# One prompt tile ahead of the others through the second output projection, and a quarter of its expert rows summed by VectorE

### Which function is being tuned?

```python
def block(x, mk, mv):
    x = x + merge_groups(ya, yb, yc, yd, out_g, w_out)
    x = x + cross_attend(rmsnorm(x, g1), ca_wq, ca_wo, mk, mv)
    x = x + peer_ffn(rmsnorm(x, g2), peer_wq, keys, u_tab, v_tab)

def peer_ffn(x, wq, keys, u_tab, v_tab):         # 8 heads, 16 rows a head
    q = (x @ wq).reshape(n, 8, 2, 128)
    s = einsum('phcd,hcnd->phcn', q, keys)       # 128 keys in each half
    top_s, top_i = top_k(s, 16)
    cand_s = top_s[..., 0, :, None] + top_s[..., 1, None, :]
    best_s, best_j = top_k(cand_s, 16)           # 16 of 256 pairs
    e_idx = rows named by best_j
    gate = softmax(best_s)
    act = gelu(einsum('pd,phkd->phk', x, u_tab[e_idx]))
    return einsum('phk,phkd->pd', gate * act, v_tab[e_idx])
```

### What does the change do?

The four `ca_wo` blocks are run for tile 1 alone, followed by its norm, its first three heads and their scores. The sample tokens' attention over their memory is cut in two and put around that norm, and its output is turned after the third head; the gathers still wait for that (`dve_cx`, `ys`). Then the four `ca_wo` blocks run for tiles 2 and 0, with the top-k of the second head between them. The norms of tiles 2 and 0 move into the first round. The 32 slots `n % 4 == 3` of tile 1 are multiplied and added by VectorE into the residual `X1`; they need no diagonal matrix and no matmul. The residual enters PSUM in round 8, behind tile 1's products. The loads of the prompt's memory keys and values move behind the first `ca_wq` block, and those of the peer keys ahead of `ca_wo`.

```diff
-    + blocks("ca_wo", "T", "A", range(4)) + blocks("ca_wo", "T", "B", range(2))
-    + blocks("peer_wq", "F", "A", range(1)) + blocks("ca_wo", "T", "B", range(2, 4))
-    + blocks("peer_wq", "F", "A", range(1, 3)) + blocks("peer_wq", "F", "all", range(3, 8))
-    + blocks("peer_wq", "F", "B", range(3))
+    + blocks("ca_wo", "T", "first", range(4)) + blocks("peer_wq", "F", "first", range(3)) + blocks("ca_wo", "T", "rest", range(4))
+    + blocks("peer_wq", "F", "all", range(3, 8)) + blocks("peer_wq", "F", "rest", range(3))
 ...
+ON_VECTOR = {n for n in range(8 * 16) if n % 4 == 3}
 ...
+COLS_OF = {..., "first": (0, P), "rest": (P, N)}
+TILES_OF = {..., "first": (1,), "rest": (2, 0)}
 ...
     ORDER:
-        + [("scross_k", None), ("cross", None), ("scross_v", None)] + [("lin", O_A + i) for i in range(4)]
-        + [("stat", (1, 1)), ("lin", O_B), ("part", 1), ("ahead", (O_B + 1, 3)), ("stat", (1, 2)), ("norm", (1, (1,))),
-           ("lin", O_B + 1), ("norm", (1, (2,)))]
-        + [("lin", HEAD_A[0]), ("score", (0, "A")), ("lin", O_C), ("lin", O_C + 1), ("first", 0), ("stat", (1, 0))]
-        + [("lin", HEAD_A[1]), ("score", (1, "A")), ("lin", HEAD_A[2]), ("score", (2, "A"))]
-        + [("residual", 1), ("norm", (1, (0,))), ("first", 1)]
+        + [("scross_k", None), ("cross", None)] + [("lin", O_A + i) for i in range(4)]
+        + [("stat", (1, 1)), ("scross_v", 0), ("norm", (1, (1,))), ("scross_v", 1), ("lin", HEAD_A[0]), ("score", (0, "A")),
+           ("first", 0), ("lin", HEAD_A[1]), ("score", (1, "A")), ("lin", HEAD_A[2]), ("score", (2, "A")), ("scross_out", None),
+           ("weights", None), ("lin", O_B), ("second", 4), ("lin", O_B + 1), ("second", 4), ("lin", O_B + 2),
+           ("second", 4), ("lin", O_B + 3), ("part", 1), ("second", 4)]
         + [("rounds", it) for it in range(NIT)] + [("finish", 2)])
 ...
     sync:
-        sp.dma_start(MK[:], io["o_memk"]).then_inc(S.sem("mk_in"), 16)
-        sp.dma_start(MV[:], ...).then_inc(S.sem("mv_in"), 16)
         for b in range(23, 28):
 ...
             load_block(Q_A + i)
+            if i == 0:
+                sp.wait_ge(*at("dve_gn", (2, GB)))
+                sp.dma_start(MK[:], io["o_memk"]).then_inc(S.sem("mk_in"), 16)
+                sp.dma_start(MV[:], ...).then_inc(S.sem("mv_in"), 16)
 ...
-        for b in range(O_A, O_A + 3):
-            load_block(b)
-        sp.wait_ge(*at("dve_cx", "ys"))
         sp.dma_start(keys[:], io["keysT"]).then_inc(S.sem("keys_in"), 16)
-        for b in range(O_A + 3, O_C + 2):
+        for b in range(O_A, O_B + 4):
             load_block(b)
 ...
     tensor, rounds(it):
+                if it == HEADS and k == 4:
+                    pe.wait_ge(*at("dve_v", HEADS * TOPK - 1))
+                    residual(1).then_inc(*inc("pe_res", 1))
+                if n not in ON_VECTOR:
+                    weighted(n, t, m)
 ...
+                if it == 0 and k in (4, 5):
+                    norm((1, ((2,), (0,))[k - 4]))
 ...
     scalar and vector, rounds(it):
+                if it == 0 and k in (1, 2):
+                    stat_x((1, (2, 0)[k - 1]))
 ...
     vector, rounds(it):
+                if n - 1 in ON_VECTOR:
+                    accumulate(n - 1)
 ...
+        def accumulate(n):
+            it, k = divmod(n, TOPK)
+            dve.wait_ge(*at("act_wv", n))
+            if n > 3:
+                dve.wait_ge(*now("dve_v"))
+            STT(X1[:, 1, :], row(n)[:, D:], M["wv"][:, it % 2, k:k + 1], X1[:, 1, :], ALU.mult, ALU.add).then_inc(*inc("dve_v", n))
 ...
     gpsimd:
-                pool.wait_ge(*at("pe_v", BEFORE[n]))
+                pool.wait_ge(*at("dve_v" if BEFORE[n] in ON_VECTOR else "pe_v", BEFORE[n]))
```

More of the change, by code:

```diff
@@ L52 @@
     + blocks("ca_wq", "F", "A", range(4)) + blocks("ca_wq", "F", "B", range(4))
-    + blocks("ca_wo", "T", "A", range(4)) + blocks("ca_wo", "T", "B", range(2))
-    + blocks("peer_wq", "F", "A", range(1)) + blocks("ca_wo", "T", "B", range(2, 4))
-    + blocks("peer_wq", "F", "A", range(1, 3)) + blocks("peer_wq", "F", "all", range(3, 8))
-    + blocks("peer_wq", "F", "B", range(3))
-)
-OUT_A, OUT_B, Q_A, Q_B, O_A, O_B, O_C, H_B = 20, 24, 28, 32, 36, 40, 43, 52
-HEAD_A = (42, 45, 46, 47, 48, 49, 50, 51)
+    + blocks("ca_wo", "T", "first", range(4)) + blocks("peer_wq", "F", "first", range(3)) + blocks("ca_wo", "T", "rest", range(4))
+    + blocks("peer_wq", "F", "all", range(3, 8)) + blocks("peer_wq", "F", "rest", range(3))
+)
+OUT_A, OUT_B, Q_A, Q_B, O_A, O_B, H_B = 20, 24, 28, 32, 36, 43, 52
+HEAD_A = (40, 41, 42, 47, 48, 49, 50, 51)
 RING = 3
@@ L65 @@
 DGS = 4
+ON_VECTOR = {n for n in range(8 * 16) if n % 4 == 3}
+ON_TENSOR = [n for n in range(SLOTS) if n not in ON_VECTOR]
+RANK = {n: i for i, n in enumerate(ON_TENSOR)}
 WCOLS = 260
@@ L70 @@
 TBV, TLF, TCV, TDV, TW = 0, 256, 260, 516, 772
-COLS_OF = {"all": (0, N), "A": (P, N), "B": (0, P), "mem": (0, MEM)}
-TILES_OF = {"all": (0, 1, 2), "A": (1, 2), "B": (0,), "mem": (0, 1)}
+COLS_OF = {"all": (0, N), "A": (P, N), "B": (0, P), "mem": (0, MEM), "first": (0, P), "rest": (P, N)}
+TILES_OF = {"all": (0, 1, 2), "A": (1, 2), "B": (0,), "mem": (0, 1), "first": (1,), "rest": (2, 0)}
+LATE = {1: 0, 2: P, 0: P + TS}
 ROUND = (1, 0, 2)
@@ L103, in added @@
 def added(i, t):
-    b = {1: (OUT_A + 3, O_A + 3), 0: (OUT_B + 3, O_C + 1), 2: (OUT_A + 3, O_A + 3)}[t][i]
+    b = {1: (OUT_A + 3, O_A + 3), 0: (OUT_B + 3, O_B + 3), 2: (OUT_A + 3, O_B + 3)}[t][i]
     return EVAC[[u for u in range(LAST[b - 1], LAST[b]) if UNITS[u][3] == t][0]][1]
@@ L339, in sbuf_map @@
     peer = at[0]
+    put("MR", B, KC * MEM)
     put("hX", KC, N)
     put("QX", B, KC, 32)
+    put("MV", 2, D)
     put("MK", KC, MEM)
-    put("MV", 2, D)
-    put("MR", B, KC * MEM)
     put("SCx", 3, 256)
@@ L352, in sbuf_map @@
     put("near", NEAR, 2 * D)
-    put("keys", 16, NK)
-    put("SA", NIT, 2, NK)
     put("dg", DGS, P)
@@ L370, in sbuf_map @@
     put("gs", 16)
-    assert at[0] <= nc.sbuf_usable_end, at[0]
+    assert at[0] <= places["QX"], at[0]
+    at[0] = places["QX"]
+    put("keys", 16, NK)
+    put("SA", NIT, 2, NK)
+    assert at[0] <= places["PTx"], at[0]
     at[0] = places["xT"]
@@ L379, in sbuf_map @@
     put("qPb", KC, N)
+    put("PART", D)
     assert at[0] <= places["const"] + 4 * CONST_AT["iota16"][0]
@@ L458, in work, with steps_of @@
         return [HEAD_A[3 + it]] if it < 5 else [H_B, H_B + 1] if it == 5 else [H_B + 2] if it == 6 else []
+    def steps_of(it, k):
+        if it == 0:
+            return range(0) if k < 6 else range(2 * k - 12, 2 * k - 10) if k < 12 else range(k, k + 1)
+        return range(len(work(it)) * k, len(work(it)) * (k + 1))
     def qP(chunk):
-        return M["qPa" if chunk < KC else "qPb"][:, chunk % KC, :]
+        return M["qPb" if chunk < KC else "qPa"][:, chunk % KC, :]
     OX = MK[:].rearrange("p c m -> p (c m)").rearrange("p (j n) -> p j n", j=2)
     CUNITS = [(h, qb) for qb in (1, 0) for h in range(4)]
-    PART = hX[:].rearrange("p k n -> p (k n)")[:, 0:D]
+    PART = M["PART"]
     GN_BANK = (6, 7, 5, 4)
@@ L615, in _ @@
             load_block(Q_A + i)
+            if i == 0:
+                sp.wait_ge(*at("dve_gn", (2, GB)))
+                sp.dma_start(MK[:], io["o_memk"]).then_inc(S.sem("mk_in"), 16)
+                sp.dma_start(MV[:], io["o_memv"].rearrange("(k p) n -> p k n", p=P)).then_inc(S.sem("mv_in"), 16)
             if b is not None:
@@ L629, in _ @@
             sp.dma_start(gr[32 * g:32 * g + 32, 0, :], XN[0:TS, 2, :]).then_inc(S.sem("xs_in"), 16)
-        for b in range(O_C + 2, len(BLOCKS)):
+        for b in range(O_B + 4, len(BLOCKS)):
             load_block(b)
@@ L744, in linear @@
             elif b == O_A:
+                pe.wait_ge(*at("dve_cx", ("o", len(CUNITS) - 1)))
+            elif b == O_B:
                 pe.wait_ge(*at("dve_cx", "ys"))
@@ L1123, in norm @@
                 pe.wait_ge(*at("dve_nx", (i, t)))
+                if i == 1 and t == 2:
+                    pe.wait_ge(*at("act_s", ("A", 2)))
                 for half in range(2):
@@ L1129, in norm @@
                     ins.then_inc(*inc("pe_nx", (i, t, half)))
-            if tiles != (1,):
+            if tiles != (1,) or i == 1:
                 pe.wait_ge(*at("act_nx", (i, tiles[-1], 1)))
@@ L1184, in scross_k, with scross_v, scross_out @@
                 ins.then_inc(*inc("pe_mr", ("k", odd)))
[L1186 to L1203, removed]
+        def scross_v(j):
+            if j == 0:
+                pe.wait_ge(*at("dve_cx", "ps"))
+                for kt in range(2):
+                    ins = tr(PS[:, 6, kt * P:(kt + 1) * P], SSx[:, kt * P:(kt + 1) * P], ident)
+                ins.then_inc(*inc("pe_cx", "pts"))
+                pe.wait_ge(*at("act_cx", "pts"))
+            for b in range(4 * j, 4 * j + 4):
+                pe.wait_ge(S.sem(f"mr{b}_in"), 16 * 2)
+            for half, kt in ((0, 0), (0, 1), (1, 0), (1, 1)):
+                for q in range(4):
```

(72 more changed lines are left out.)

3 lines of the change are left out of this document (removed).

### Where does the old version spend its time?

The page is one execution under the profiler, slowest core; times in us unless marked ns, Lnnn a source line. Parts: engine busy times, 40 slices in busy tenths (PEclk is TensorE's granted clock), DMA queues, the critical chain, the costliest instruction groups (busy, mean ns, idle before and its releaser), DMA issues.

```text
span 1208.6 us, 13385 instructions
## 1 busy us (share of the span) xinstructions
PE 1057.2 (87%) x4626; PEld 594.3 (49%) x4626; DVE 667.2 (55%) x1716; ACT 447.3 (37%) x1269; POOL 392.1 (32%) x382
## 2 busy tenths in 40 slices
PE   7999999899899997999999898887778778877776
PEld 5778876675697675544454454322223222222111
DVE  2462236456411338666576667676767676666554
ACT  3232220234122223444443445345434443444343
POOL 0510004650000002534453354463444344444430
PEclk9999999899999998999999999999999999999989
DMA  9431242833996779999999999999999999999994
GB/s 350 159 105 36 70 128 70 303 130 120 357 399 260 317 238 361 428 425 427 426 428 426 427 427 426 428 425 426 427 426 427 427 426 428 425 428 426 427 427 185
DMA packets 62499, 404.92 MB, mean 335 GB/s; under 512 B 8608, under 2 KB 11616, under 8 KB 15968
## 3 DMA queue, kind: packets, MB, share of 16 engines
q0 software_dynamic: 43520, 306.24, 60.4%
q1 hardware_dynamic: 16320, 95.63, 20.8%
q10 hardware_dynamic: 2592, 2.20, 0.5%
HBM read 398.10 MB, written 5.42 MB: 334 GB/s over the span
## 4 chain that ended last, share of the span: by engine, by line
PE 55%; DMA 29%; ACT 8%; DVE 3%; POOL 2%; issue 2%; SPq 0%; ACTq 0%; POOLq 0%; DVEq 0%
PE ps L1255 19%; DMA near<-peer_uv,idx 18%; PE ps L710 14%; DMA far<-peer_uv,idx 9%; PE ps L718 8%; PE ps L839 2%; ACT dg L1600 1%; PE ps L1238 1%; ACT L1580 1%; ACT L1591 1%; DMA W<-w_in 1%; DVE near L2193 1%; DMA W<-w_out 1%; ACT wv L1595 1%; DMA W<-ca_wq 1%
## 5 line engine op out<-in xcount | busy, mean ns | idle before, releaser
L1255 PE MATMUL ps<-near,dg 128*128 128x512 f32 (+1 forms) x896 | 438.0, 615 | 81.6 <-ACT dg L1600 81.6
L2283 POOL DMA_INDIRECT near<-peer_uv,idx x224 | 252.4, 1127 | 408.1 <-PE ps L1255 297.2
L2193 DVE CUSTOM_DVE_ANT_0 near<-near,XN 128x1024 f32<-128x1024 f32 x206 | 252.1, 1224 | 137.0 <-DMA near<-peer_uv,idx 136.2
L1255 PEld LDWEIGHTS ps<-near,dg 128*128 128x128 f32 (+1 forms) x896 | 156.8, 187 | 296.2 <-ACT dg L1600 160.4
L1591 ACT ACTIVATE gl<-act 128x1 f32<-128x1 f32 x288 | 58.1, 202 | 325.6 <-DVE act L2193 325.3
L710 PE MATMUL ps<-xT,W 128*128 128x288 f32 (+2 forms) x832 | 172.5, 344 | 3.7 <-ACT xT L1528 1.6
L710 PEld LDWEIGHTS ps<-xT,W 128*128 128x128 f32 x832 | 133.4, 191 | 71.7 <-issue 57.3
L1255 PE MATMUL ps<-far,dg 128*128 128x512 f32 (+1 forms) x256 | 125.7, 623 | 30.4 <-ACT dg L1600 30.4
L1600 ACT ACTIVATE dg<-const,wv 128x128 f32<-128x128 f32 (+1 forms) x288 | 113.1, 393 | 9.4
L1255 PEld LDWEIGHTS ps<-far,dg 128*128 128x128 f32 (+1 forms) x256 | 40.9, 175 | 114.1 <-ACT dg L1600 72.7
L2283 POOL DMA_INDIRECT far<-peer_uv,idx x64 | 68.1, 1065 | 82.5 <-PE ps L1255 75.2
(11 more groups left out here) (411 smaller groups left out, 1128.2 us busy)
## 6 DMA issues: line engine op xcount, KB each, us to landing
W<-peer_wq SPq DMA_DIRECT2D x11, 1024.0 KB, 7.6
W<-w_in SPq DMA_DIRECT2D x10, 1024.0 KB, 4.8
W<-w_out SPq DMA_DIRECT2D x8, 1024.0 KB, 6.6
MR<-mk_s SPq DMA_DIRECT2D x8, 1024.0 KB, 9.5
W<-ca_wq SPq DMA_DIRECT2D x8, 1024.0 KB, 7.8
MR<-mv_s SPq DMA_DIRECT2D x8, 1024.0 KB, 10.8
W<-ca_wo SPq DMA_DIRECT2D x8, 1024.0 KB, 7.2
W<-ca_wk SPq DMA_DIRECT2D x4, 1024.0 KB, 5.0
```

What stands on the lines that cost most here:

```text
L1255: ins = mm(PS[0:m, 2 + 2 * t + half, :], dg[:, n % DGS, 0:m], row(n)[:, D + half * 512:D + (half + 1) * 512], start=False, stop=False, ski ...
L2193: V.tensor_tensor_reduce(out=u, in0=u, in1=x, scale=1.0, scalar=0.0, op0=ALU.mult, op1=ALU.add, accum_out=M["act"][:, par, k:k + 1]).then_ ...
L2283: G.indirect_dma_start(row(n), None, io["peer_uv"], bass.IndirectOffsetOnAxis(ap=M["idx3"][:, it % 3, k:k + 1], axis=0))\
```

### How long did it take before?

| | before |
|---|---|
| median of 3 runs | 1208.12 us (1206.63 to 1209.36) |
| profiled execution: time, span | 1210.43 us, 1208.6 us |
| TensorE busy | 1057.2 us (87%) |
| VectorE busy | 667.2 us (55%) |
| ScalarE busy | 447.3 us (37%) |
| DMA moved | 404.92 MB, mean 335 GB/s |
| gathers (software queue) | 306.24 MB, 60.4% of 16 engines |
| chain that ended last | PE 55%, DMA 29%, ACT 8%, DVE 3% |

### Faster or slower?

The edit cost 1.2% of the run time.

| | before | after |
|---|---|---|
| median | 1208.74 us (4 runs, 1206.63 to 1210.27) | 1227.72 us (4 runs, 1224.02 to 1230.01) |
| profiled execution: time, span | 1210.43 us, 1208.6 us | 1225.79 us, 1224.0 us |
| TensorE, VectorE, ScalarE busy | 1057.2, 667.2, 447.3 us | 1022.1, 703.8, 440.1 us |
| DMA moved | 404.92 MB | 404.90 MB |
| chain that ended last | PE 55%, DMA 29% | PE 41%, DMA 35%, DVE 7%, issue 4% |

The ratio is 1.0125, with a 95% interval of 1.0094 to 1.0156: the change made the kernel slower. (The quotient of the two medians is 1.0157. Timed again later, the kernel before had medians of 1211 to 1213 us, and against those the changed kernel's median is 1.012 to 1.014 times as long.) TensorE has 35 us less to do, VectorE 37 us more, and the bytes are the same.

The account below looks back on a forecast made before the run. The prediction took DMA transfers to bound the kernel from 470 us on. From 1208.1 us it took a 1 us gain ahead of the rounds and added 5 us of idle DMA, giving 1212 us, range 1204 to 1218.

Parts of the forecast that it names:

- The transfers set the end from 470 us on: From 470 us on: DMA stays full at 426 to 428 GB/s, so taking a quarter of TensorE's row products brings no byte sooner.
- The gathers start 6 us earlier: Ahead of the rounds: sample attention and three heads end near 454 us, so gathers start about 6 us before the old 460.33.
- Two weight blocks move behind the first gather: Around the first gather: two blocks that had landed before it now follow, 2.1 MB or 4.9 us, leaving a 1 us gain.
- Round 0 leaves 8.5 us idle: Round 0: late first row and two norm statistics idle DMA by 3.5, 4 and 1 us, counted as 5 us after overlap.
- the discount for overlap: Round 0: overlap saves part of the 3.5, 4 and 1 us of idle DMA, leaving 5 us.
- The rival: Statistics hide behind a ring still holding rows, w_out wait shrinks 1.9 us, earlier gathers count fully: 1203 us; faster 0.27.
- Moving the memory loads: Ahead of the rounds: putting the memory loads behind w_out shifts the start by up to 2 us either way.

### Why was the prediction right in direction and wrong in size?

The kernel took 1227.72 us, and the kernel before 1208.74; the ratio is 1.0125 (1.0094 to 1.0156). The prediction said slower, 1212 us, in a range of 1204 to 1218. Two terms of its sum failed: it put a gain of 1 us ahead of the rounds, where 5.2 us were lost, and 5 us of idle DMA time into round 0, where 10.3 us were lost. The main cause is unused DMA time, made by the new order of the stages: 5.2 us up to 480 us and 10.3 us in the first rounds, 15.5 us by the rates of the windows where the spans of the two traces differ by 15.4. An experiment that loaded `ca_wo` first, cut the late projection blocks to the sample tokens and left the two norm statistics out of round 0 brought the ratio to 1.0005 (0.9984 to 1.0025), with the vector sums still in. It does less work than the kernel before, so it places the loss and doesn't show that the order could do without it.

- *The transfers set the end from 470 us on, and relieving TensorE brings nothing.* Right for the old order: with the vector sums alone added to the kernel before, the ratio was 1.0009 (0.9993 to 1.0025), at an unchanged 427 GB/s. (VectorE's work was read a little low: 26 us in 40, where the rows have 27.16 in 40 and 26.57 in 41.90.) Incomplete for the new one: taking the sums out of the changed kernel raised the ratio to 1.0200. Once the rows are used late, TensorE must catch up, and with all 16 slots of a round it was slower at it: after the last stop its gathers went out 2.26 us apart instead of 1.80, and DMA ran at 369 GB/s at 512 to 570 us instead of 415.
- *The gathers start 6 us earlier, near 454 us.* Wrong: the first went out at 459.01 us, 1.3 us earlier. TensorE's start on `ca_wo` was forecast at 408.5 and came at 408.44. Missed was what 7 us without work do to its clock: the granted clock was 0.73 at 401.0 to 408.4 us and 0.59 at 408.4 to 416.0, between the levels of 1.2 and 2.4 GHz, and the four blocks took 17.1 us instead of 14.6. Half of the sample attention took 6.6 us instead of 3.6, after a wait of 3.4 us for ScalarE. The two make up about the 5 us between forecast and measurement. The Trainium skill, "TensorE: Matmul & The Clock Gate", Part 1, names these two levels as the two states to be seen; the trace agrees, with 1.00 while TensorE was fed and 0.50 in single stretches of 4 us. Loading `ca_wo` first removed the wait and 3.0 us of the blocks, moved the first gather to 450.81, and gave 4.8 us of span. An early first gather isn't enough, though: in the trace of a kernel with three later weight loads moved ahead in their queue, and the same code for the sample attention, the second slowdown didn't occur, the first gather came at 455.46, and the span was shorter by 0.2 us only.
- *Two weight blocks move behind the first gather, 4.9 us, which leaves a gain of 1 us.* The kind of cost was right, the sum was not, and this is the term with the wrong sign. At 412 to 458 us DMA ran at 153 GB/s instead of 219, 7.1 us of its time; the loads went out at 415.2 us and 418.7 to 425.9, and then none until 445.2, since the three weight buffers were full and norm and sample attention free none. With a start only 1.3 us earlier nothing pays for it, and the net by 480 us is 5.2 us lost.
- *Round 0 leaves 8.5 us idle, of which overlap saves some: 5 us.* The mechanism was right, the term mis-sized. The first slot's product came at 484.2 (forecast: first row near 479), DMA moved only 117 GB/s from 482 to 490, and 10.3 us of DMA time more than before were lost; the discount for overlap had no row behind it. Slots 1 and 2 took 6.3 us each, as forecast. Eight gathers, the ninth to the sixteenth, took 25.9 us instead of 16.2, with a granted clock of 0.79 at 480 to 512 us. Without the statistics the sixteenth gather came 8.3 us earlier, and without tile 0 in the late blocks the ninth came 6.6 us earlier; but the spans fell by only 2.8 and 3.5 us. That each edit left another hold in place is the likely reason; the two spans are too close to the changed kernel's to show it.
- *The rival, that the statistics hide behind rows still in the ring.* It didn't happen: the ring was dry before the ninth gather. Its other part, that the wait for `w_out` shrinks, came true: 1.61 us before, none after.
- *Moving the memory loads shifts the start by up to 2 us either way.* TensorE left the cross attention at 401.4 us, where the prediction read 403.3 in the kernel before. But it was 404.1 and 407.1 in two later traces with the same code up to there, so this step can't be judged.

A later idea, that part of the loss came from three weight loads held in their queue behind a wait, fell as well: with them moved ahead the ratio was 1.0150 (1.0099 to 1.0200), and the gap in DMA moved from 482 to 490 us to 490 to 530. In the same trace the clock fell at another place, so the run refutes the gain and doesn't isolate its reason.

What stays open: how the 15 us split by ratio. The intervals of the single edits overlap that of the change, and single traces vary by several us, so their shares aren't known. Also open is whether the clock costs by itself, ahead of the rounds or in round 0; it wasn't varied alone.

### What carries over to other kernels?

Where transfers are saturated to the end, look for the last moment at which they are not, and ask of a change whether it moves that moment. Here that moment lies in the first rounds, near 570 us, and not at the first gather: a ring of buffers is worth only as much as the pace at which its first rows are used. It follows, though no run here tried it, that one-time work (norms, table loads, a partial sum) belongs where the ring is full and its consumer has slack. And count the DMA time that is lost, window by window: in nine traces it gave the difference of the spans within about 1 us, while no single gather did. Engine time freed on a saturated stretch is worth nothing, but it turns into catching-up speed once a stretch ahead of it has run dry.

### What did the runs show of the hardware?

- From 580 to 1180 us, where the gathers of 8 KB rows fill the transfers, all nine kernels moved 424 to 428 GB/s in every stretch of 40 us, with one core running. The Trainium skill, "DMA: Bandwidth & Descriptors", section "Where 436 GB/s comes from", gives 435 GB/s as the ceiling of the SBUF ports, which these rates stay just under; it also says that about 358 binds transfers from HBM, and these, reads from HBM for the most part (398 MB of reads in the whole kernel), were faster.
- A change of ScalarE's function table took 1.28 us, and the next activation began 0.01 us behind it (486.69, 1.28, 487.98). The Trainium skill, "ScalarE: Activation LUTs", section "What ACT_TABLE_LOAD costs", has 1283 ns for the load, which agrees, and a drain of about 1380 ns besides, which does not show between these instructions.
- TensorE's clock after a stop was not the same each time. After the same wait of 3.35 us for ScalarE, and with the same code, half of the sample attention took 6.58 us in the changed kernel and 3.64 in the one with three weight loads moved ahead; the clock from 412 to 458 us was 0.90 and 0.99, and the first gather came 3.5 us earlier in the second.
- The same weight load that lands in 4.8 us on quiet queues took 9.7 us beside the first eight gathers; TensorE stood 0.5 us for it in the changed kernel, and 6.8 us where the blocks ahead of it were short.
